# Prompt attention: value products in pieces of one key tile, and the copies of turned weights ahead of the step's exponentials

## The diff under test

The value products of a branch are issued one key tile at a time, ahead of the turn of each of the next four steps, and the product with the compressed values comes with the fourth piece. ScalarE copies the turned weights ahead of the exponentials of the step, and VectorE copies its group ahead of the step's weighing. ScalarE's copies of the output move to steps 12, 21 and 30.

```diff
-                def values(i, br):
+                def values(i, br, j):
+                    if j == 0:
+                        for g in range(2):
+                            pe.wait_ge(turn_out[g], 8 * i + 4 * br + 4)
+                        if br == 0:
+                            pe.wait_ge(cT_out, 4)
+                            if i >= 2:
+                                pe.wait_ge(o_out, i - 1)
                     for g in range(2):
-                        pe.wait_ge(turn_out[g], 8 * i + 4 * br + 4)
-                    if br == 0:
-                        pe.wait_ge(cT_out, 4)
-                        if i >= 2:
-                            pe.wait_ge(o_out, i - 1)
-                        for g in range(2):
-                            M(psO(i)[half[g]], vc_p[0:NKC_P, half[g]], pcT[0:NKC_P, i, g].rearrange("p m q -> p (m q)"),
-                              start=True, stop=False)
-                    for j in range(i + 1):
-                        for g in range(2):
-                            last = M(psO(i)[half[g]], vrow[:, br, j, half[g]],
-                                     pT_of(i, br, g)[:, j].rearrange("p m q -> p (m q)"),
-                                     start=False, stop=(br == 1 and j == i))
-                    last.then_inc(pv_mm if br == 0 else o_mm, 1)
-
-                for k in range(N + LAG + 1):
+                        last = M(psO(i)[half[g]], vrow[:, br, j, half[g]], pT_of(i, br, g)[:, j].rearrange("p m q -> p (m q)"),
+                                 start=(br == 0 and j == 0), stop=(br == 1 and j == i))
+                    if j == i:
+                        last.then_inc(pv_mm if br == 0 else o_mm, 1)
+
+                def values_compressed(i):
+                    for g in range(2):
+                        M(psO(i)[half[g]], vc_p[0:NKC_P, half[g]], pcT[0:NKC_P, i, g].rearrange("p m q -> p (m q)"),
+                          start=False, stop=False)
+
+                def values_piece(group, s):
+
+                    i, br = units[4 * group][0:2]
+                    if s <= i:
+                        values(i, br, s)
+                    if s == 3 and br == 0:
+                        values_compressed(i)
+
+                for k in range(N + LAG):
                     if k < N:
                         scores(k)
-                    if LAG <= k < N + LAG:
+                    if k >= LAG + 4:
+                        values_piece((k - LAG) // 4 - 1, (k - LAG) % 4)
+                    if k >= LAG:
                         turn(k - LAG)
                     if 2 <= k < 6:
                         turn_compressed(k - 2)
-                    if k >= LAG + 4 and (k - LAG) % 4 == 0:
-                        values(*units[k - LAG - 1][0:2])
+                for s in range(4):
+                    values_piece(N // 4 - 1, s)
 ...
             def _(dve):
 ...
+                    if k >= LAG:
+                        turned(k - LAG)
                     if 1 <= k <= N:
                         weigh(k - 1)
-                    if k >= LAG:
-                        turned(k - LAG)
 ...
             def _(act):
 ...
                 for k in range(N + LAG):
+                    if k >= LAG:
+                        turned(k - LAG)
                     if k < N:
                         weights(k)
-                    if k >= LAG:
-                        turned(k - LAG)
                     if 2 <= k < 6:
                         compressed_turned(k - 2)
-                    if k >= 12 and (k - 12) % 8 == 0:
-                        output((k - 12) // 8)
+                    if k >= 12 and (k - 12) % 9 == 0 and k < N:
+                        output((k - 12) // 9)
                 output(3)
```

## What the kernel has to compute

```python
def nsa_core(q, q_pos, kc, vc, n_blocks, gather_sel, kw, vw, kw_pos, gates):
    ...
    s_c = jnp.einsum('btgmd,bngd->btgmn', qg, kc.astype(F32))
    p_c = masked_softmax(s_c, (c_idx * CMP_STRIDE + CMP_LEN - 1 <= t)[None, :, None, None, :])
    o_c = jnp.einsum('btgmn,bngd->btgmd', p_c, vc.astype(F32))
    ...
    s_s = jnp.einsum('btgmd,btgkd->btgmk', qg, k_g.astype(F32))
    p_s = masked_softmax(s_s, (pos_g <= q_pos[None, :, None, None])[:, :, :, None, :])
    o_s = jnp.einsum('btgmk,btgkd->btgmd', p_s, v_g.astype(F32))
    s_w = jnp.einsum('btgmd,bkgd->btgmk', qg, kw.astype(F32))
    ...
    p_w = masked_softmax(s_w, mask_w[None, :, None, None, :])
    o_w = jnp.einsum('btgmk,bkgd->btgmd', p_w, vw.astype(F32))
    g = gates.reshape(B, Tq, 3, NSA_KV_HEADS, NSA_GROUP)[..., None]
    o = g[:, :, 0] * o_c + g[:, :, 1] * o_s + g[:, :, 2] * o_w
```

## Where the time went without the edit

| | before |
|---|---|
| median of 3 runs | 1494.44 us (1494.28 to 1502.11) |
| profiled execution, its own time | 1493.29 us |
| its span | 1491.7 us |
| TensorE (PE) busy | 1244.8 us, 83% of the span |
| VectorE (DVE) busy | 508.3 us, 34% |
| ScalarE (ACT) busy | 268.8 us, 18% |
| GpSimd (POOL) busy | 215.2 us, 14% |
| mean granted clock of TensorE | 0.913 of full speed |

### Profiler output for the unedited kernel

One profiled execution on the slowest core, in us unless ns is written; L12 is line 12 of the kernel. 1 busy time (PEld: TensorE's weight loads), 2 busy tenths in 40 slices (PEclk: granted clock), 3 DMA queues, 4 the chain that ended last, 5 costly groups with the idle time before them and its releaser, 6 DMA issues. The chain is left out here.

```text
span 1491.7 us, 26188 instructions
## 1 busy us (share of the span) xinstructions
PE 1244.8 (83%) x10510; PEld 765.6 (51%) x10510; DVE 508.3 (34%) x1108; ACT 268.8 (18%) x564; POOL 215.2 (14%) x249
## 2 busy tenths in 40 slices
PE   6999999989998696676488999699788888778882
PEld 5557875779997464333256765333333333333330
DVE  5222035934656463664443124312201111101113
ACT  2014013301221132543010022211101111101100
POOL 0012000213002440243300100011111111111100
PEclk9999997997999698799698999799989999989996
DMA  7242011243003782343775930499999999999994
GB/s 289 93 154 65 0 61 39 84 114 39 5 4 113 245 233 86 100 113 126 213 271 203 408 132 29 157 362 398 396 411 409 409 403 410 408 404 416 412 394 183
DMA packets 93643, 327.90 MB, mean 220 GB/s; under 512 B 25657, under 2 KB 61930, under 8 KB 79226
## 3 DMA queue, kind: packets, MB, share of 16 engines
q1 hardware_dynamic: 75306, 294.74, 52.5%
q0 software_dynamic: 10704, 23.86, 4.9%
q10 hardware_dynamic: 7520, 7.69, 1.6%
HBM read 309.45 MB, written 28.85 MB: 227 GB/s over the span
## 5 line engine op out<-in xcount | busy, mean ns | idle before, releaser
L2883 DVE TENSOR_TENSOR e_g<-e_g,PS 64x512 f32<-64x512 f32 x32 | 22.1, 690 | 304.4 <-ACT e_g L2845 304.4
L2780 PE MATMUL PS<-first,e_xs 128*64 128x512 f32 x352 | 88.0, 657 | 21.1 <-DMA first<-in_w_exp_up 20.4
L2780 PE MATMUL PS<-big,e_xs 128*64 128x512 f32 x352 | 84.9, 638 | 18.9 <-DMA big<-in_w_exp_up 18.2
L2780 PE MATMUL PS<-second,e_xs 128*64 128x512 f32 x320 | 76.7, 635 | 18.6 <-DMA second<-in_w_exp_up 18.6
L1029 PE MATMUL PS<-scr 128*128 128x272 f32 x352 | 83.7, 400 | 2.1 <-PEq L3009 1.1
L2719 POOL DMA_INDIRECT xe<-scratch_h_dram,toks x32 | 30.3, 947 | 353.8 <-PE PS L2770 269.1
L1029 PEld LDWEIGHTS PS<-scr 128*128 128x128 f32 x352 | 68.0, 194 | 17.1 <-issue 1.5
L329 PE MATMUL PS<-p_w,scr 128*128 128x512 f32 (+1 forms) x192 | 72.7, 540 | 2.5 <-ACT p_ev L378 2.5
L318 PE MATMUL PS<-scr,p_w 128*128 128x272 f32 (+2 forms) x320 | 73.9, 393 | 0.0
L2845 ACT ACTIVATE e_g<-PS 64x512 f32<-64x512 f32 x32 | 18.9, 591 | 285.7 <-PE PS L2780 285.7
L2780 PEld LDWEIGHTS PS<-first,e_xs 128*64 128x64 f32 x352 | 29.9, 151 | 78.1 <-issue 77.2
(11 more groups left out here) (573 smaller groups left out, 2134.4 us busy)
## 6 DMA issues: line engine op xcount, KB each, us to landing
first<-in_w_exp_gate SPq DMA_DIRECT2D x11, 2048.0 KB, 27.9
first<-in_w_exp_up SPq DMA_DIRECT2D x11, 2048.0 KB
first<-in_w_exp_down SPq DMA_DIRECT2D x11, 2048.0 KB, 25.1
big<-in_w_exp_gate SPq DMA_DIRECT2D x11, 2048.0 KB, 28.3
big<-in_w_exp_up SPq DMA_DIRECT2D x11, 2048.0 KB, 32.8
big<-in_w_exp_down SPq DMA_DIRECT2D x11, 2048.0 KB
second<-in_w_exp_up SPq DMA_DIRECT2D x10, 2048.0 KB, 33.8
second<-in_w_exp_gate SPq DMA_DIRECT2D x10, 2048.0 KB, 28.7
```

The source lines that it names most:

```text
L2780: last = M(ps, xs[:, b, c, :], w[s][m][:, c * DE:c * DE + DE], start=(c == 0), stop=(c == KC - 1))
L2883: V.tensor_tensor(g[:, b, :], g[:, b, :], psU, ALU.mult).then_inc(h_out, 1)
```

## On the chip

Run time went down by 1.1%.

After the change the kernel took 1479.12 us (median of 4 runs, 1477.61 to 1483.9). The kernel before, run beside it, took 1496.77 us (median of 4, 1494.28 to 1502.11). The ratio is 0.9893, with a 95% interval of 0.9867 to 0.992: faster by 1.07%, some 16 us (12 to 20). The profiled execution took 1479.74 us and its span is 1478.0 us (1491.7 before). Over the whole span TensorE is busy for 1244.9 us, as long as before (1244.8 us), in as many instructions (10510); what went away is in the main waiting. In the code after, the scores are still line 1663 and the turning line 1674; the value products are line 1696, ScalarE's exponentials line 1827 and its copy of turned weights line 1836 (1815 and 1824 before).

A forecast was written before the change was run, and what follows sets the result against it. The prediction took the loop round four engines, not one engine, to set prompt attention's pace. Spreading 7 us, early copies 2 us net and filled waits 1.5 us were summed as 10 us, giving 1484.5 us, range 1480 to 1491.

The forecast's parts named there:

- the early copies: Prompt attention: copying turned weights earlier takes part of turning's 17.5 us wait for ScalarE, but exponentials wait for turning; 2 us net.
- its way to the other side: Early copy ties each exponential to a turn behind a product piece, 0.93 us later in half the steps: 1502 us; slower 0.04.
- The blocks: Six blocks of value products inside prompt attention's loop, with three compressed products, were said to stop it some 14 us.
- the spreading of the value products: Pieces fall into TensorE's idle time in smaller query tiles: 7 us gained; behind the last scores they fill waits: 1.5 us.
- 3.1 us of TensorE in a step: Last query tile: a step needs 1.13 + 1.07 + 0.93 us of TensorE against 2.81 before, so only part is hidden.
- The bound: End of the stage: DMA moved only 8 GB/s from 690 us, so about 12 us can be gained before the cache copy ends last.

## Review

### Why the prediction was right in direction and too small

It forecast 1484.5 us, a gain of 10 us, in a range of 1480 to 1491; the measured median is 1479.12 us, 0.9 us below the range, and the gain by the ratio some 16 us. The table has the distances in us, all from the start of the first step's exponentials (work: to the issue of the output stores; stage: to the issue of the next stage's first transfer). TensorE runs the same 408 matmul instructions in the work of every kernel here; the last two columns are the time in which they ran, as the profile models it, and the rest of the work, in which no matmul ran.

| kernel | work | stage | matmuls running in the work | none running |
|---|---|---|---|---|
| before | 106.59 | 114.12 | 79.27 | 27.3 |
| VectorE's copy ahead, alone | 113.49 | 121.03 | 87.20 | 26.3 |
| pieces alone | 95.52 | 103.04 | 76.79 | 18.7 |
| whole block ahead of the turn, both copies ahead | 93.51 | 101.05 | 77.14 | 16.4 |
| both copies ahead, alone | 93.03 | 100.57 | 78.93 | 14.1 |
| ScalarE's copy ahead, alone | 91.85 | 99.38 | 80.19 | 11.7 |
| the change | 86.92 | 98.87 | 76.79 | 10.1 |
| the change, window cache copy issued first | 87.04 | 94.58 | 77.19 | 9.9 |

**The main cause is the place of ScalarE's copy of the turned weights.** Put ahead of the step's exponentials, with the value products still in blocks and VectorE as before, it brings the next stage forward by 14.7 us of the 15.3 us of the whole change. The one run of it took 1477.01 us, against 1497.67 us for the kernel before beside it, and below all 16 other runs of the kernel before (1487.71 to 1499.67 us). VectorE's copy alone showed no gain (one run, 1497.93 us). The mechanism shows in the rows of the kernel before:

```profile
680.70 0.68 ACT L1815 ACTIVATE a_E<-PS,a_mx 128x512 f32<-128x512 f32 x1
...
681.36 0.59 ACT L1824 ACTIVATE a_pT<-PS 128x512 f32<-128x512 f32 x1
...
683.10 1.13 PE L1663 MATMUL PS<-a_kT,a_qT 64*128 64x512 f32 x4
```

The scores at 683.10 us needed only the PSUM buffer that the exponentials at 680.70 us gave free. But on TensorE they stood behind the turn at 682.10 us, this turn waited 1.77 us for ScalarE's copy of the turn before it (681.36 us), and on ScalarE the copy stood behind the exponentials. Over the stage turning waited 17.5 us in this way. With ScalarE's copy alone put ahead, the waits of the stage are (waiter, releaser, total us, times, longest):

```profile
ACT a_pT L1824 <- PE PS L1674: 17.1, 10, 3.3
ACT a_E L1815 <- DVE a_mx L1757: 16.0, 27, 5.0
...
PE PS L1674 <- ACT a_pT L1824: 0.7, 2, 0.3
```

Turning's wait for the copy went from 17.5 to 0.7 us. ScalarE's wait for the turn grew by 11.5 us (5.6 to 17.1), but its wait for the maximum fell by 27.7 us (43.7 to 16.0), with the scores no longer behind a waiting turn. The Trainium skill, "Trainium Architecture — The Big Picture", section "Inside one NeuronCore", says that each engine has its own instruction stream and that engines synchronize only through semaphores; the trace agrees, the 17.5 us being waits of one engine for an instruction that stood late in the stream of another.

**The step that failed is the size of this term.** The prediction counted 2 us net for the early copies: part of the 17.5 us of waits, less what the exponentials would lose by waiting for a turn. Alone they measured 13.6 us of work (both) and 14.7 us (ScalarE's). The wait that it set against the gain did come, but it replaced a longer wait of ScalarE, the one for the maximum, instead of adding to it. The same holds for its way to the other side, 1502 us by exponentials held by a turn behind a piece: in the whole change ScalarE's wait for turning grew from 5.6 to 18.2 us, while its wait for the maximum fell by 34.1 us.

**The blocks were a real cost, but not the main one.** The prediction gave the spreading of the value products 7 us in the loop (first step's exponentials to the last step's) and 1.5 us behind it. Alone the pieces took 10.2 us off the loop and 0.9 us off the rest, 11.1 us of work; on top of ScalarE's copy the rest of the change took 4.9 us (91.85 to 86.92). The two do not add: 14.7 and 11.1 us alone make 25.8, together 19.7 us. Both act in part on the same wait: with the pieces alone, turning's wait for ScalarE's copy fell from 17.5 to 4.8 us. And once both copies stand ahead, the spread products are hardly hidden in TensorE's idle time: going from blocks to pieces took the six steps that hold a block from 23.4 to 14.5 us and made the other 25 longer, 52.8 to 60.2 us (starts of the exponentials in the two traces). In the last query tile the forecast held: 3.1 us of TensorE in a step, 3.09 us measured, where TensorE is busy for 20.64 of 21 us.

**The bound was put in the right place, but too low.** The prediction read from DMA's fall to 8 GB/s at 690 us that about 12 us could be gained before the window cache copy ends last. With ScalarE's copy alone 14.7 us came off the work and off the stage alike. With the whole change work shrank by 19.7 us, and 4.4 us of that did not reach the end: the next stage began 11.95 us behind the stores' issue instead of 7.53 us. With the copy issued at the start of the stage it was 7.54 us, and the kernel took 1473.83 us. This is also why the rest of the change adds so little to ScalarE's copy: of its 4.9 us, 0.5 us reached the next stage in these two traces (99.38 to 98.87 us).

**The clock is a small share of the gain.** In the loop before, TensorE's granted clock fell twice from 1.00 to 0.50, that is from 2.4 to 1.2 GHz, at about 620 to 626 and 667 to 671 us; the means of two stretches around the falls are 0.57:

```profile
619.00:627.00 8.00, 7.18 (x26) 3.00 (x27) 4.16 (x15) 3.67 (x15) 3.12 (x3) 0.57 0.45 133
667.00:671.00 4.00, 4.00 (x16) 2.05 (x14) 2.19 (x6) 1.83 (x5) 1.89 (x1) 0.57 0.84 261
```

The changed kernel ran at 1.00 from 615 us to the end of its work. How much the clock is worth shows in the time in which the matmuls ran, 79.27 us before and 76.79 us after. The windows of the work, before and with ScalarE's copy alone:

```profile
596.24:702.83 106.59, 79.27 (x408) 38.10 (x408) 64.77 (x166) 52.48 (x169) 40.08 (x32) 0.91 0.34 109
```

```profile
597.79:689.64 91.85, 80.19 (x408) 36.92 (x408) 63.03 (x166) 53.54 (x169) 40.09 (x32) 0.93 0.38 127
```

Of the change's 19.7 us of work, 2.5 us is matmul time and 17.2 us is waiting. With ScalarE's copy alone matmul time is even 0.9 us longer than before, so all of its 14.7 us is waiting. VectorE's copy alone ran at a lower clock (0.83 in the work, 87.20 us of matmuls); its waiting is 1.0 us less than before. The times of whole runs go with the clock too: the 16 runs of the kernel before took 1497.32 to 1499.67 us at a mean clock of 0.903 to 0.905, and 1487.71 to 1491.56 us at 0.914 and 0.915. The run of ScalarE's copy alone was at 0.915 and the run of the kernel before beside it at 0.904, so the 20.7 us between these two is too much for its gain; against the runs before at 0.915 it is 10.7 to 14.1 us. Whether a fall of the clock came because TensorE had idled, or by the run, was not tried, and the order of the kernels whose last columns lie within 2 or 3 us of each other is not shown.

### What to carry to other kernels

Before moving products between steps, ask of each wait on an in-order engine where its releaser stands in its own engine's program: a small copy behind long work of a later step can hold up the whole loop, and a swap of two lines may give most of what a rearrangement gives (here 14.7 of 15.3 us). A new wait that a change brings is to be set against the waits that it replaces on the same engine, and not only against the gain. Two cures that act on one wait do not add, so each is to be measured alone. And when a stage gets shorter, look at what was issued to be done by its old end: here a background copy took 4.4 us of the gain, and issuing it first gave them back.

### What the runs showed of the hardware

The next stage waits for the output stores and for the window copy, which SyncE issued ahead of them, and it came later when the copy was still in flight. With the window copy issued 16 us ahead of the stores it began 11.95 us behind their issue; with the window copy 22.7 us ahead (in the kernel with ScalarE's copy of the weights alone moved) or at the start of the stage, 7.53 and 7.54 us. The Trainium skill, "DMA: Bandwidth & Descriptors", section "Queues, rings and completion order", says that descriptors on each DMA engine are consumed in ring order; the numbers agree with it, and no run here tells it apart from shared bandwidth, or from a wait for the copy itself.
